# Stick-breaking attention: later key blocks summed on GpSimd before the product

## What was changed

For key block 1, and for block 0 in unit 2, one product per later block becomes one product (twice, rounded part and rest) for the next block's first 128 columns and one for all the columns beyond, over a sum of the later blocks that GpSimd makes. The sum stands in `aft`, and is split by GpSimd into `afh` and `afl`, which lie in a buffer of weight chunks that is idle during the stage. VectorE's first operation of a later unit, which overwrites `za`, also waits until GpSimd has read it.

```diff
--- before.py
+++ after.py
@@ -1860,7 +1860,13 @@
         sph = mem.left("sph", [128, 2, NS], F32R)
         spl = mem.left("spl", [128, 2, NS], F32R)
         wtt = mem.left("wtt", [128, 2, 512])
+        aft = mem.left("aft", [128, 272])
         assert mem.lo <= csb_at
+        idle = 4096 * (last_chunk("sbv", 3) % NH)
+        afh = nc.alloc_sbuf_tensor_at("afh", [128, 2, 416], F32R, offset=whi_at + idle)
+        afl = nc.alloc_sbuf_tensor_at("afl", [128, 2, 416], F32R, offset=wlo_at + idle)
+        s_t = sig("s_t", [(hh, x) for hh in range(16)
+                          for x in ("own", "add", "end", "hi1", "lo1", "all", "hi0", "lo0")])
 
         ntri, nones, large = (csr_[:, 128 * q:128 * q + 128] for q in range(3))
 
@@ -2072,19 +2078,23 @@
                     hh, q = units[u]
                     s2_ = hh % 2
                     e.wait_ge(*s_l.at(u))
+                    if q:
+                        e.wait_ge(*s_t.at(hh, "lo1" if q == 1 else "lo0"))
                     for (kb, a, n, col) in UN[q]:
                         for sv in (sph, spl):
                             ins = e.matmul(psum[:, u % 6, col:col + n], ntri, sv[:, s2_, UO[q] + col:UO[q] + col + n], start=False,
                                            stop=False, skip_group_check=True)
-                        for later in range(kb + 1, 5):
-                            lo_ = max(a, 128 * later)
-                            if lo_ >= a + n:
-                                continue
-                            m = a + n - lo_
-                            src = kb_at[later] + lo_ - 128 * later
-                            for sv in (sph, spl):
-                                ins = e.matmul(psum[:, u % 6, col + lo_ - a:col + n], nones, sv[:, s2_, src:src + m],
-                                               start=False, stop=False, skip_group_check=True)
+                        after = [(128 * later, a + n, sv[:, s2_, kb_at[later]:kb_at[later] + a + n - 128 * later])
+                                 for later in range(kb + 1, 5) if 128 * later < a + n for sv in (sph, spl)]
+                        if kb == 1:
+                            after = [(256, 384, sv[:, s2_, kb_at[2]:kb_at[2] + 128]) for sv in (sph, spl)]
+                            after += [(384, 528, sv[:, s2_, 0:144]) for sv in (afh, afl)]
+                        elif kb == 0 and q == 2:
+                            after = [(128, 256, sv[:, s2_, kb_at[1]:kb_at[1] + 128]) for sv in (sph, spl)]
+                            after += [(256, 528, sv[:, s2_, 144:416]) for sv in (afh, afl)]
+                        for t0, t1, sums in after:
+                            ins = e.matmul(psum[:, u % 6, col + t0 - a:col + t1 - a], nones, sums, start=False, stop=False,
+                                           skip_group_check=True)
                     ins.then_inc(*s_c.up(u))
                 if 0 <= u - 1 < NU:
                     w = u - 1
@@ -2108,6 +2118,36 @@
                     w = u + 4
                     e.wait_ge(*(s_w.at(w - 6) if w >= 6 else b_v.at(3, w - 3)))
                     scores_pe(e, w)
+
+        def sba_pool(e):
+
+            for hh in range(16):
+                z0, z1, i = za[:, 0, :], za[:, 1, :], hh % 2
+                h1_, l1_, h0_, l0_ = afh[:, i, 0:144], afl[:, i, 0:144], afh[:, i, 144:416], afl[:, i, 144:416]
+                if hh == 0:
+                    e.wait_ge(*w_used.at(last_chunk("sbv", 3)))
+                else:
+                    e.wait_ge(*s_t.at(hh - 1, "lo0"))
+                e.wait_ge(*s_sp.at(3 * hh))
+                e.tensor_copy(aft[:, 0:128], z0[:, 0:128]).then_inc(*s_t.up(hh, "own"))
+                e.tensor_tensor(aft[:, 128:272], z0[:, 128:272], z0[:, 272:416], ALU.add).then_inc(*s_t.up(hh, "add"))
+                e.wait_ge(*s_t.at(hh, "add"))
+                e.tensor_tensor(aft[:, 256:272], aft[:, 256:272], z0[:, 416:432], ALU.add).then_inc(*s_t.up(hh, "end"))
+                if hh >= 2:
+                    e.wait_ge(*s_c.at(3 * (hh - 2) + 1))
+                e.wait_ge(*s_t.at(hh, "end"))
+                e.tensor_copy(h1_, aft[:, 128:272]).then_inc(*s_t.up(hh, "hi1"))
+                e.wait_ge(*s_t.at(hh, "hi1"))
+                e.tensor_tensor(l1_, aft[:, 128:272], h1_.bitcast(F32), ALU.subtract).then_inc(*s_t.up(hh, "lo1"))
+                e.wait_ge(*s_sp.at(3 * hh + 1))
+                e.wait_ge(*s_t.at(hh, "lo1"))
+                e.tensor_tensor(aft[:, :], z1[:, 128:400], aft[:, :], ALU.add).then_inc(*s_t.up(hh, "all"))
+                if hh >= 2:
+                    e.wait_ge(*s_c.at(3 * (hh - 2) + 2))
+                e.wait_ge(*s_t.at(hh, "all"))
+                e.tensor_copy(h0_, aft[:, :]).then_inc(*s_t.up(hh, "hi0"))
+                e.wait_ge(*s_t.at(hh, "hi0"))
+                e.tensor_tensor(l0_, aft[:, :], h0_.bitcast(F32), ALU.subtract).then_inc(*s_t.up(hh, "lo0"))
 
         def sba_act(e):
             def logs(w):
@@ -2154,6 +2194,8 @@
                 e.wait_ge(*s_z.at(w))
                 if w >= 3:
                     e.wait_ge(*s_l.at(w - 3))
+                    if units[w - 3][1] < 2:
+                        e.wait_ge(*s_t.at(units[w - 3][0], "all" if units[w - 3][1] else "end"))
                 e.tensor_scalar(zv, ps, 20.0, None, ALU.min).then_inc(*s_ax.up(w))
 
             def log_(w):
@@ -3093,6 +3135,7 @@
             gate_pool(e)
             ffn_pool(e, F0, True)
             sbp_pool(e)
+            sba_pool(e)
             ffn_pool(e, F1, True)
             win_pool(e)
             watt_pool(e)
```

## The computation

```python
z = jnp.einsum('bhqd,bhkd->bhqk', q_blk, k).astype(jnp.float32) * scale
valid = (key_pos[None, :] < q_pos[:, None]) & (key_pos[None, :] >= PAD)
log_1m = jnp.where(valid, jax.nn.log_sigmoid(-z), 0.0)
log_after = lax.cumsum(log_1m, axis=3, reverse=True) - log_1m
w = jnp.where(valid, jnp.exp(jax.nn.log_sigmoid(z) + log_after), 0.0)
return jnp.einsum('bhqk,bhkd->bhqd', w.astype(v.dtype), v)
```

## The kernel as it stood

| | |
|---|---|
| time, median of 3 (lowest, highest) | 2997.71 us (2992.64, 3000.24) |
| profiled execution: time, span | 2993.15 us, 2991.4 us |
| busy, whole span: PE, DVE, ACT, POOL | 97%, 60%, 43%, 16% |
| busy in 1160 to 1312 us (152 us): PE, DVE, ACT, POOL | 150.80, 85.35, 103.31, 0.00 us |
| granted TensorE clock in that stretch | 1.00 |
| block-sum products of one head and of the next begin at | 1194.57 and 1203.74 us |

### Its profile

How to read it: one execution, slowest core, us unless ns; L and a number is a source line. 1 busy time by engine, 2 the same in 40 slices (tenths; PEclk the granted TensorE clock), 3 DMA queues, 4 the chain that set the end, 5 groups by cost and what they waited for, 6 DMA issues and landing times.

```text
span 2991.4 us, 46812 instructions
## 1 busy us (share of the span) xinstructions
PE 2913.9 (97%) x19658; PEld 2583.3 (86%) x19658; DVE 1797.0 (60%) x2666; ACT 1300.3 (43%) x2153; POOL 483.1 (16%) x405
## 2 busy tenths in 40 slices
PE   6998999999999999999999999999999999999999
PEld 6997887899999999999999977667888878788887
DVE  7776664579597453547949757655535543465453
ACT  4575664344243455644424445654323332343231
POOL 0002221123032000002303313001202111121020
PEclk9998997999999999999999999999999999999999
DMA  2210000245554321025545520102232222223232
GB/s 103 89 53 36 2 2 6 75 156 183 170 170 164 113 88 36 1 79 183 176 164 189 188 99 29 43 17 83 94 97 88 97 90 93 91 85 101 90 97 86
DMA packets 79554, 284.34 MB, mean 95 GB/s; under 512 B 8528, under 2 KB 9296, under 8 KB 78576
## 3 DMA queue, kind: packets, MB, share of 16 engines
q1 hardware_dynamic: 79344, 281.35, 28.1%
HBM read 274.96 MB, written 6.36 MB: 94 GB/s over the span
## 4 chain that ended last, share of the span: by engine, by line
PE 93%; DVE 4%; ACT 2%; issue 1%; POOL 1%; DMA 0%; SPq 0%; DVEq 0%; ACTq 0%
PE psum L348 67%; PE psum L2733 2%; PE psum L1893 2%; PE psum L912 2%; PE psum L2104 2%; PE psum L2086 1%; PE psum L2077 1%; PE psum L1269 1%; PE psum L848 1%; PE psum L539 1%; PE psum L1319 1%; PE psum L1286 1%; PE psum L2430 1%; PE psum L2727 1%; PE psum L2721 1%
## 5 line engine op out<-in xcount | busy, mean ns | idle before, releaser
L303 DVE TENSOR_TENSOR wlo<-wraw,whi 128x1024 fp32r<-128x1024 f32 (+2 forms) x398 | 507.7, 1297 | 614.7 <-ACT whi L296 605.8
L296 ACT CAST whi<-wraw 128x1024 fp32r<-128x1024 f32 (+2 forms) x398 | 396.3, 1021 | 495.2 <-PE psum L348 460.6
L431 DVE CUSTOM_DVE_ANT_0 araw<-araw,cond 128x1024 f32<-128x1024 f32 x112 | 181.1, 1654 | 0.0
L348 PE MATMUL psum<-f0xh,whi 128*128 128x264 f32 x704 | 143.1, 285 | 0.0
L348 PE MATMUL psum<-f0xh,wlo 128*128 128x264 f32 x704 | 143.0, 285 | 0.0
L348 PE MATMUL psum<-f0xl,whi 128*128 128x264 f32 x704 | 142.4, 284 | 0.0
L348 PE MATMUL psum<-f1xh,whi 128*128 128x258 f32 x704 | 141.9, 283 | 0.0
L348 PE MATMUL psum<-f1xh,wlo 128*128 128x258 f32 x704 | 141.9, 283 | 0.0
L348 PE MATMUL psum<-f1xl,whi 128*128 128x258 f32 x704 | 141.4, 282 | 0.0
L348 PE MATMUL psum<-f2xh,whi 128*128 128x512 f32 x352 | 139.1, 395 | 1.0 <-DVE f2xl L592 1.0
L348 PE MATMUL psum<-f3xh,whi 128*128 128x512 f32 x352 | 139.1, 395 | 1.0 <-DVE f3xl L592 1.0
(11 more groups left out here) (515 smaller groups left out, 8193.9 us busy)
## 6 DMA issues: line engine op xcount, KB each, us to landing
wraw<-d_w SPq DMA_DIRECT2D x357, 512.0 KB, 3.4
araw<-d_ada SPq DMA_DIRECT2D x112, 512.0 KB, 3.3
wraw<-d_w SPq DMA_DIRECT2D x32, 384.0 KB, 3.6
hn<-d_h SPq DMA_DIRECT2D x4, 528.0 KB, 7.9
hres<-d_h SPq DMA_DIRECT2D x1, 2112.0 KB, 8.2
spill<-hres SPq DMA_DIRECT2D x1, 2112.0 KB, 7.4
hres<-spill SPq DMA_DIRECT2D x1, 2112.0 KB, 8.5
cond<-d_cond SPq DMA_DIRECT2D x2, 1024.0 KB, 4.8
```

Of the source, the lines that this page charges most:

```text
L296: e.copy(whi[0:rows, n % NH, 0:kt * cols], wraw[0:rows, n % NR, 0:kt * cols]).then_inc(*w_hi.up(n))
L303: e.tensor_tensor(wlo[0:rows, n % NH, 0:kt * cols], wraw[0:rows, n % NR, 0:kt * cols], whi[0:rows, n % NH, 0:kt * cols].bitcast(F32), ALU. ...
L348: ins = e.matmul(psum[0:bw, b0 + nb * len(sl) + si, 0:ln], l_ if z == 2 else h_, (xp.lo if z == 1 else xp.hi)[:, k, o:o + ln], start=k == ...
L431: e.tensor_tensor_reduce(out=w, in0=w, in1=self.c[:, col, :], scale=1.0, scalar=0.0, op0=ALU.mult, op1=ALU.add, accum_out=ada[:, ly, blk, ...
```

## Expected

The prediction took TensorE to bound the attention stage: 12.5 us saved, less 3.8 us given back at pair ends, left 8.7, less another half for VectorE, giving 2989.5 us, range 2984 to 2997.

## Timing with the edit

About level: a run takes 0.21% less time than it did.

| | before | after |
|---|---|---|
| time, median of 13 | 2997.71 us | 2991.57 us |
| ratio, 95% interval | | 0.9979 (0.9970 to 0.9988) |
| profiled execution: time, span | 2993.15, 2991.4 us | 2992.88, 2991.1 us |
| block sums' first product to the output projection's first | 1167.37 to 1311.02: 143.65 us | 1171.76 to 1306.18: 134.42 us |
| one pair of heads in the middle of the stage | 18.37 us | 17.26 us |

The kernel became faster by 6.1 us (3.6 to 9.0). The two profiled spans hardly differ, because the rest of that one execution took 9 us longer; this is told further down.

A forecast was written before the change was run, and what follows sets the result against it.

The forecast's parts named there:

- TensorE bounds the stage, so what it drops comes off the end: Stick-breaking attention: TensorE's chain has no gap, 9.17 us a head, so saved work shortens it until another engine's chain takes over.
- The products save 0.78 us a head, 12.5 in all: Block-sum products on TensorE: block 1 falls from 0.59 to 0.34 us, block 0 from 0.95 to 0.42, over 16 heads.
- GpSimd keeps pace, about 5 us a head: GpSimd's sums of 1392 columns a head: 4.0 us, about 5 with eight hand-overs, off the path.
- Half a microsecond off for VectorE slowed beside GpSimd: Attention stage: another half microsecond taken off the 8.7 us left, for VectorE slowed beside GpSimd.
- The slack of 0.30 us at the 512-column unit is used up, 0.48 us a pair, 3.8 us in all: At pair ends, weights delayed by output copies are ready 0.30 us early; 0.48 us is given back for 8 pairs.
- The time, 2989.5 us: Whole kernel: 2989.5 us, range 2984 to 2997, with 0.45 for faster by over 0.3%.
- the 8.2 forecast: Net gain forecast from the attention stage: 8.7 us left after the pair ends, less another half microsecond.

## Review

### Why the prediction was right in its size, and where one step was wrong

The main cause: in the attention stage TensorE sets the pace, and with six products a head fewer it needs 13.1 us less for 16 heads; 4.2 us of that go back because, at the seven places where one pair of heads follows another, TensorE comes to the copying of the pair's output before ScalarE and VectorE have finished it, 0.60 us each time. The stage became 9.2 us shorter (143.65 to 134.42 us), the whole kernel 6.1 us faster (3.6 to 9.0), 2991.57 us after 2997.71.

- *TensorE bounds the stage, so what it drops comes off the end.* Right. In the stretch of 152 us it was busy for 150.80 us before and 149.64 after, and with the output copies cut from 528 to 16 columns its shorter work appeared in full: the stage took 130.19 us, against 143.33 for the old kernel with the same cut. (VectorE was busy for 56% of the stretch before, not for two thirds; nothing hung on it.)
- *The products save 0.78 us a head, 12.5 in all.* Right in mechanism, slightly small: 0.82 us a head, 13.14 in all. In blocks 1 and 0 the four products that are left took 0.40 and 0.47 us, not the 0.34 and 0.42 that pairs priced from other units gave, but the products right behind them became shorter too: the same-block pair from 0.27 to 0.21 us, the six value products from 0.99 to 0.88. In the modelled ends of pipelined products the price of a row is partly its neighbour's.
- *GpSimd keeps pace, about 5 us a head.* Right. From the first copy of a head at 1192.86 to the end of the last rest at 1197.92 it took 5.06 us, and TensorE used the sums at 1200.00 and 1202.67, 4.4 and 4.8 us after each was ready and the first of them 7.3 us after the head's first logs, where 6.5 was foreseen. With GpSimd summing for two heads only the stage was 0.24 us shorter, and a pair took 17.26 us as before.
- *Half a microsecond off for VectorE slowed beside GpSimd.* A guess, and on the safe side: one operation went from 598 to 732 ns in the mean, off the chain, and GpSimd's work for 14 of 16 heads cost the stage 0.24 us at most.
- *The slack of 0.30 us at the 512-column unit is used up, 0.48 us a pair, 3.8 us in all.* The sum was near (4.23 us), the step was wrong, and the nearness is in part luck: 0.60 us at seven places instead of 0.48 at eight. The slack was read at one consumer of the copies. The copies have an earlier one: the first value products of the next pair write to the same PSUM banks, and TensorE was already waiting there before the change (eight products took 1.15 us instead of 1.10, and the stage fell by 0.32 us when the old kernel's copies were cut short). So what block 1 saves ahead of this point was lost at every pair's end: with block 1 alone summed the pair took 18.12 us instead of the 17.88 that a slack of 0.30 us allows. The second wait is the one that was foreseen; in the changed kernel the two take 0.29 and 0.31 us by the chain (0.11 + 0.18 and 0.04 + 0.27), of which 0.05 were there before. That it is one copy with two consumers was shown by moving VectorE's copy behind its next operation, the bounding of a later unit: the second wait vanished, the first grew, and the pair stayed at 17.28 us (17.26 without the move).
- *The time, 2989.5 us.* The stage gave 9.2 us, more than the 8.2 forecast, and the medians show 6.1. What is missing goes with TensorE's clock elsewhere, by the profiles. In the two profiled executions the stage began at 1167.37 and 1171.76 us, with granted clocks of 0.92 and 0.90 between 225 and 600 us (means of stretches at its two levels, 2.4 and 1.2 GHz), and from the stage's end on they took 1680.4 and 1684.9 us, with 1.00 and 0.97 between 1700 and 1900 us. The stage itself had 1.00 in both. Nothing ahead of the stage was changed, and over the seven profiled kernels of this study its start lies anywhere from 1164.14 to 1172.65 us. Nor does the slower end need the change: the old kernel with its copies cut short had 0.97 there as well, and took 1684.4 us from the stage's end on. The start follows the clock less closely: the same kernel also had 0.90 between 225 and 600 us, and began the stage at 1167.95. Of the executions on record those with the same mean clock of 0.984 compare better: a median of 2998.49 us for five of the old kernel, taken with the experiments, and 2990.49 for six of the new one, 8.0 us apart. The 13 executions of the new kernel had clocks of 0.980 to 0.985, those of the kernel with two heads summed, which has the same work on TensorE, 0.983 to 0.988 at 2989.24 us. Whether the lower clocks were chance was not tried.

One operation of VectorE slowed beside GpSimd: its rest, with two operands in SBUF, took 0.93 or 0.94 us instead of 0.60 in six heads of 15, where a subtraction of GpSimd had begun 0.02 or 0.03 us ahead of it. In one head, with 0.01 us between the two starts, GpSimd's subtraction took 0.97 us instead of 0.50. VectorE's maximum, with one operand in PSUM, stayed at 597 ns. By the Trainium skill, "SBUF — State Buffer", section "SBUF: two separate sides", an operation of VectorE with two operands in SBUF and one of GpSimd that reads SBUF exclude each other for their whole length, as they share a pair of ports. The trace agrees as far as it goes: where VectorE was held up, it lost 0.34 of the 0.47 us that GpSimd's operation still lasted, where GpSimd was, 0.47 of 0.61, and spans of GpSimd are rough.

GpSimd's groups in the kernel after (1176 to 1302 us: mean ns of one after the comma):
```profile
L2150 POOL TENSOR_TENSOR afl<-aft,afh 128x272 fp32r<-128x272 f32 x15 | 11.7, 782 | 1.2
L2141 POOL TENSOR_TENSOR afl<-aft,afh 128x144 fp32r<-128x144 f32 x15 | 7.9, 527 | 1.2
...
L2148 POOL CAST afh<-aft 128x272 fp32r<-128x272 f32 x15 | 6.4, 428 | 1.9
L2139 POOL CAST afh<-aft 128x144 fp32r<-128x144 f32 x15 | 4.6, 303 | 1.9
```
The means hold a few operations that VectorE held up; most of the single ones took 0.50 and 0.77 us (subtraction, 144 and 272 columns) and 0.30 and 0.41 (rounding copy). So from 144 to 272 columns the subtraction grows by 0.27 us, 2.1 ns a column, and the rounding copy by 0.11 us, 0.9 ns a column. The Trainium skill, "GPSIMD Engine Reference", section "3.1 Elementwise — side-by-side cycle accounting", gives about 2.6 cycles an element for two inputs, which at the 1.2 GHz of its specifications is an estimate of 2.2 ns; the measured 2.1 lies near it.

### What to carry to other kernels

When the engine that sets the pace gets less work, its gain ends at the first thing that another engine hands it too late. So look up every consumer of that hand-over, also those that only wait for a buffer to come free: the slack of the change is that of the earliest consumer, not that of the one the trace shows most clearly. To learn what remains to be had, cut the suspected hand-over short in the old and the new kernel alike; a reordering that serves one consumer ahead of the other may only move the wait.

### What was not expected of the hardware

- A wait of TensorE cost more than the idle time of its products. At a pair's end the eight value products began 0.11 us late, but then took 1.28 us instead of 1.10 in the chain; the six came 0.04 us late and took 1.15 instead of 0.88. The pair shows the whole 0.6 us (17.26, and 16.64 with the copies cut short). The weight loads show more of it: they sat idle 0.2 and 0.3 us each time (1.3 and 1.6 us over six times). So a wait is better priced by the weight loads' idle time, or by the pair, than by that of the products.
- GpSimd beside a busy VectorE was paced well by the shorter rows of other stages (728 ns for 256 columns): its eight operations sum to 67.72 us over 16 heads, 4.2 us a head, for an estimate of 4.0.
